# Rows of the activation table 2080 bytes apart instead of 2048, and two small attention tables laid over another

**Profiler page.** How to read it: one execution, slowest core, us unless ns; L and a number is a source line. 1 busy time by engine, 2 the same in 40 slices (tenths; PEclk the granted TensorE clock), 3 DMA queues, 4 the chain that set the end, 5 groups by cost and what they waited for, 6 DMA issues and landing times.

```text
span 2794.9 us, 38959 instructions
## 1 busy us (share of the span) xinstructions
PE 2778.7 (99%) x14898; PEld 2386.6 (85%) x14898; DVE 1822.0 (65%) x2878; ACT 1411.6 (51%) x2001; POOL 747.6 (27%) x411
## 2 busy tenths in 40 slices
PE   9999999999999999999999999999999999999998
PEld 7888888888888888888888888888888888999886
DVE  6567666877777655555555555566777876555555
ACT  5455654455555544454444444546655555444454
POOL 0012200388888888810000000001202111000000
PEclk9999999999999999999999999999999999999999
DMA  8654478877777777777777777766665556666664
GB/s 274 210 166 131 152 254 307 260 190 189 189 192 189 191 189 189 189 219 224 211 220 224 212 238 229 226 211 188 187 182 158 159 152 192 189 187 188 189 197 157
DMA packets 199017, 559.01 MB, mean 200 GB/s; under 512 B 53344, under 2 KB 69872, under 8 KB 195888
## 3 DMA queue, kind: packets, MB, share of 16 engines
q1 hardware_dynamic: 161744, 556.04, 64.9%
q0 software_dynamic: 36944, 0.41, 2.7%
q10 hardware_dynamic: 144, 0.07, 0.0%
HBM read 535.32 MB, written 21.12 MB: 199 GB/s over the span
## 4 chain that ended last, share of the span: by engine, by line
PE 95%; DVE 2%; ACT 1%; DMA 1%; issue 1%; SPq 0%; POOL 0%; DVEq 0%; ACTq 0%
PE bank L544 94%; PE bank L556 1%; DVE wlo L955 1%; ACT whi L1719 1%; DMA raw<-in_w_dk 0%; DMA VV<-in_xT 0%; ACT aX L1719 0%; ACT L1719 0%; DVE QKb L958 0%; DMA c_scratch<-cT 0%; DVE AT L1220 0%; DVE HB L958 0%; DVE lbs L1229 0%; ACT scr L1719 0%; ACT DD L1719 0%
## 5 line engine op out<-in xcount | busy, mean ns | idle before, releaser
L955 DVE TENSOR_TENSOR wlo<-raw,whi 128x1024 fp32r<-128x1024 f32 (+1 forms) x965 | 1193.6, 1238 | 850.6 <-ACT whi L1719 847.3
L1719 ACT ACTIVATE whi<-raw 128x1024 fp32r<-128x1024 f32 (+1 forms) x967 | 1018.3, 1056 | 999.4 <-PE bank L544 987.7
L544 PE MATMUL bank<-aX,whi 128*128 128x512 f32 (+1 forms) x4000 | 967.4, 391 | 0.0
L544 PE MATMUL bank<-whi,aX 128*128 128x512 f32 x2944 | 910.5, 390 | 1.1 <-ACT whi L1719 0.6
L544 PEld LDWEIGHTS bank<-aX,whi 128*128 128x128 f32 (+1 forms) x4000 | 728.1, 188 | 142.2 <-issue 3.7
L1679 POOL DMA_INDIRECT gate_scratch<-gate,place x256 | 588.9, 2300 | 249.3 <-DMA gate_scratch<-HB 170.0
L544 PEld LDWEIGHTS bank<-whi,aX 128*128 128x128 f32 x2944 | 552.4, 188 | 119.1 <-DVE aX L958 1.9
L544 PE MATMUL bank<-wlo,aX 128*128 128x512 f32 x1472 | 571.7, 389 | 1.5 <-DVE wlo L955 1.4
L544 PEld LDWEIGHTS bank<-aX,wlo 128*128 128x128 f32 (+1 forms) x3984 | 513.1, 191 | 21.1 <-issue 0.5
L544 PE MATMUL bank<-aX,wlo 128*128 128x256 f32 (+1 forms) x3984 | 529.2, 283 | 0.1
L544 PEld LDWEIGHTS bank<-wlo,aX 128*128 128x128 f32 x1472 | 276.2, 188 | 59.8 <-DVE wlo L955 3.1
(11 more groups left out here) (233 smaller groups left out, 1908.2 us busy)
## 6 DMA issues: line engine op xcount, KB each, us to landing
raw<-in_w_down SPq DMA_DIRECT2D x256, 512.0 KB
raw<-in_w_up SPq DMA_DIRECT2D x256, 512.0 KB
raw<-in_w_in SPq DMA_DIRECT2D x176, 512.0 KB
raw<-in_w_out SPq DMA_DIRECT2D x32, 512.0 KB
gate_scratch<-HB SPq DMA_DIRECT2D x16, 1024.0 KB, 7.5
raw<-in_w_pq SPq DMA_DIRECT2D x32, 512.0 KB
raw<-in_w_o SPq DMA_DIRECT2D x32, 512.0 KB
raw<-in_w_pg SPq DMA_DIRECT2D x32, 512.0 KB
```

Source lines behind the costliest of these rows:

```text
L544: return e.matmul(o, lhsT, rhs, start=start, stop=stop, skip_group_check=True)
L955: e.tensor_tensor(wlo[:, s, 0:n], raw[:, r, 0:n], whi[:, s, 0:n].bitcast(F32), ALU.subtract).then_inc(s_lo, 1)
L1719: return e.activation(o, i, f, **k)
```

**Timings so far.**

- median of 3 runs: 2796.41 us (2795.93 to 2796.8)
- profiled execution: 2796.8 us, span 2794.9 us
- TensorE matmul busy: 2778.7 us, 99%
- TensorE weight load busy: 2386.6 us, 85%
- VectorE, ScalarE, GpSimd busy: 1822.0, 1411.6, 747.6 us
- mean granted TensorE clock: 0.998 of full speed
- the chain that ended last: TensorE 95%, VectorE 2%, ScalarE 1%, DMA 1%, issue 1%

**Computes.**

```python
xn = rms_norm(h, attn_norm_gain[layer])
proj = xn @ w_in[layer]                       # 2048 x 6160
...
u = jnp.take(expert_down, ec, axis=0)         # PEER: down and up, 16384 x 2048 each
hdn = jax.nn.gelu(jnp.einsum('ted,td->te', u, xc))
vsel = jnp.take(expert_up, ec, axis=0)
return jnp.einsum('te,ted->td', gc * hdn, vsel)
...
h = rmsnorm(x, norm_mix_g[i])
u = h @ w_in[i]                               # second block: 2048 x 12288
```

**Change tried.** The rows of `aX` are put 520 values (2080 bytes) apart instead of 512 (2048 bytes), so that row k begins at 32 k modulo 128 bytes of the first one; the table grows by 512 bytes on each partition. The ring and the buffer of the up projection keep their shape and lie in the same memory. The tables `cT` (16 x 256) and `fbr` (16 x 1) lose memory of their own and are laid over `EB`, the exponentials of the attention heads, which begins in the place where `fbr` began, moved by those 512 bytes. No instruction is added or taken away.

```diff
@@ -17,6 +17,7 @@
 NEG = -1.0e30
 EPS = 1e-6
 UNIT = 1024
+AROW = 520
 NRAW = 4
 NSPL = 3
 LAG = 2
@@ -182,7 +183,8 @@
     raw = alloc(ctx, "raw", [128, NRAW, UNIT])
     whi = alloc(ctx, "whi", [128, NSPL, UNIT], F32R)
     wlo = alloc(ctx, "wlo", [128, NSPL, UNIT], F32R)
-    aX = alloc(ctx, "aX", [128, 16, 512], F32R)
+    aXs = alloc(ctx, "aX", [128, 16 * AROW], F32R)
+    aX = aXs[:, :].rearrange("p (k c) -> p k c", k=16)
     ident = small[:, 0:128]
     iota = small[:, 128:256]
 
@@ -202,9 +204,8 @@
     MB = alloc(A, "MB", [128, 4, 384])
     rt = alloc(A, "rt", [128, 4, 256])
     fgs = alloc(A, "fgs", [128, 4, 256])
-    fbr = alloc(A, "fbr", [16, 1])
-    cT = alloc(A, "cT", [16, 256])
     EB = alloc(A, "EB", [128, 6, 384])
+    cT, fbr = EB[0:16, 0, 0:256], EB[0:16, 1, 0:1]
     PB = alloc(A, "PB", [128, 6, 384])
     dn = alloc(A, "dn", [128, 6, 6])
     ones = alloc(A, "ones", [128, 256])
@@ -253,8 +254,8 @@
     CD = hb(31616, 1024).rearrange("p (b h n) -> p b h n", b=2, h=2)
     GT = gate[:, :, :].rearrange("p t (h n) -> p t h n", h=8)
     zeros = hb(29568, 2048)
-    gbuf = aX[:, 8:16, :].rearrange("p a c -> p (a c)").rearrange("p (i n) -> p i n", i=2)
-    wring = aX[:, 0:8, :]
+    gbuf = aXs[:, 8 * AROW:8 * AROW + 4096].rearrange("p (i n) -> p i n", i=2)
+    wring = aXs[:, 0:4096].rearrange("p (a c) -> p a c", a=8)
     NW = 8
     E_.close()
 
@@ -410,7 +411,7 @@
             return mD[:, kt // 2 + kt % 2 * 4, :]
         if name == "fox":
             return mF[:, kt, :]
-        return aX[:, mix_row(kt) if name == "mix" else kt, :]
+        return aX[:, mix_row(kt) if name == "mix" else kt, 0:512]
 
     PLACE = {(kind, pair): q for q, (kind, pair, _) in enumerate(PAIRS)}
     DONE = [q for t in HEAD_TICKS for q, _, _, phase in HEADS[t] if phase == "D"]
@@ -472,12 +473,12 @@
                 e.dma_start(X[:, 1, :], I["x"][:, D:2 * D]).then_inc(s_x[1], 16)
             if u == 11:
                 e.dma_start(attc[:, :], I["att"]).then_inc(s_att, 16)
-                e.dma_start(fbr[:, :], I["forget_bias"]).then_inc(s_att, 16)
+                e.dma_start(fbr, I["forget_bias"]).then_inc(s_att, 16)
             now = u - NRAW - NSPL + 1
             if now == G["fg", 0].end + 1:
 
                 w.wait_ge(s_fc, 2)
-                e.dma_start(c_d, cT[:, :]).then_inc(s_cd, 16)
+                e.dma_start(c_d, cT).then_inc(s_cd, 16)
                 w.wait_ge(s_cd, 16)
                 e.dma_start(CB[:, :, :].rearrange("p h c -> p (h c)"),
                             c_d.rearrange("h c -> (h c)").unsqueeze(0).to_broadcast([128, 4096])).then_inc(s_cb, 16)
@@ -701,7 +702,7 @@
                     kt = 8 * j + k
                     ready(kt)
                     if high:
-                        last = mm(o, whi[:, s, k * 128:k * 128 + 128], aX[:, row(kt), :], kt == 0, final and k == 7)
+                        last = mm(o, whi[:, s, k * 128:k * 128 + 128], aX[:, row(kt), 0:512], kt == 0, final and k == 7)
                     else:
                         last = mm(o[:, 256:512], wlo[:, s, k * 128:k * 128 + 128], aX[:, row(kt), 0:256], False, False)
             last.then_inc(s_mm, 1)
@@ -1266,7 +1267,7 @@
                 tt(fm, fm, fu, ALU.subtract).then_inc(s_fc, 1)
                 w.wait_ge(s_fc, 1)
                 w.wait_ge(s_one, 1)
-                e.tensor_tensor_scan(cT[:, :], ones[0:16, :], fm, 0.0, ALU.mult, ALU.add).then_inc(s_fc, 1)
+                e.tensor_tensor_scan(cT, ones[0:16, :], fm, 0.0, ALU.mult, ALU.add).then_inc(s_fc, 1)
             if SQ0 <= u < SQ0 + 4:
                 t, g = (u - SQ0) // 2, 2 * ((u - SQ0) % 2) + 1
                 w.wait_ge(s_x[t], 16)
@@ -1435,7 +1436,7 @@
         evacuated(RF)
         tt(fz, banks[b][0:16, 0:256], rowsR[0:16, :], ALU.mult).then_inc(s_free[b], 1)
         evacuated(g.fills[0])
-        e.tensor_scalar(fz, fz, fbr[:, 0:1], None, ALU.add).then_inc(s_fz, 1)
+        e.tensor_scalar(fz, fz, fbr, None, ALU.add).then_inc(s_fz, 1)
         w.wait_ge(s_fz, 1)
         e.tensor_scalar(fm, fz, 0.0, None, ALU.min).then_inc(s_fz, 1)
         steps(g)
```

**Forecast.** The prediction took TensorE to bound the kernel, with 95% of the chain of waits on it. It summed 2796.4 + 79 (further lines for `aX` rows) - 2.4 (EB on a line) = 2873 us, range 2788 to 2884.

**Outcome.** New time over old: 1.0078, so slower.

| | before | after |
|---|---|---|
| median | 2796.42 us (2795.93 to 2796.8, 4 runs) | 2818.4 us (2818.2 to 2819.17, 4 runs) |
| ratio after/before | | 1.0078, 95% interval 1.0066 to 1.0091 |
| profiled execution, span | 2796.8 us, 2794.9 us | 2819.17 us, 2817.2 us |
| TensorE matmul busy | 2778.7 us | 2801.7 us |
| granted TensorE clock | 0.998 | 0.998 |

The kernel is 22.0 us slower. TensorE's matmul time grew by 23.0 us; VectorE and ScalarE kept theirs (1821.1 and 1411.3 us), and so did the clock.

What follows compares the result with a forecast made beforehand.

Steps and rivals of the forecast that it cites:

- the cost that was named, a further line of the row itself: Matmuls streaming `aX` rows: a row beginning off a 128-byte line touches one more line, 13.3 ns each, 79 us in all.
- TensorE bounds it, no instruction is added, only addresses move: Whole kernel: the chain of waits lies 95% on TensorE; the change moves only the addresses that TensorE reads.
- Six transposes of EB at 135 ns against four of DD at 110 ns show a fifth line at 25 ns: Attention-head transposes: a stationary operand off the lines costs 25 ns more, for touching five lines in place of four.
- the 2.4 us: Gain from putting EB on a line: 16 head pairs times 6 transposes times 25 ns, all on the path.
- A row off a line touches one more line, 13.3 ns, three rows in four, 7936 matmuls: 79 us: Matmuls with `aX` as moving operand: three rows in four pay a further line, 79 us, all on TensorE's path.
- If only the 512-column matmuls pay, 2834 us: Matmuls streaming `aX`: milder case, only the 512-column ones pay for a further line, kernel at about 2834 us.
- `aX` as the stationary operand is hidden under 512 moving columns: Matmuls with `aX` stationary: a 135 ns load fits into the 228 ns of the stream, so no cost.
- The rival of no change, a further line read in idle time of the port: `aX` streams: the 32 extra columns are idle port time, only EB's gain stays, 2794 us; within 0.2% had chance 0.33.
- The rival in which equal places cost and unequal ones give time back: `aX` matmuls: different starts in a line return part of 13 ns, 2740 us or less; faster had chance 0.10.

**Why the prediction had the direction and not the size.**

**The main cause.** The kernel went from 2796.4 to 2818.4 us because the change moved the rows of `aX` against the weights, the other operand that TensorE reads at the same time. While one matmul streams its moving operand, the weights of the next are loaded. When the two begin a multiple of 512 bytes apart, as in all projections of the kernel before (called the same place here), a 512-column matmul settles at 226.7 ns and a 256-column one at 120.0 ns, with means of 228.4 and 119.5 ns; with the weights in their place and the rows of `aX` 2080 bytes apart, each row 32 bytes further on, the means were 232.9 and 119.2 ns, and 512-column matmuls with `aX` as the stationary operand went from 227.0 to 232.7 ns. That it is the difference, and not where a row begins, was shown by moving operands by 32 bytes: with all rows of `aX` moved alone the kernel took 2811.5 us, and with the weights moved as well the old paces came back exactly, at 2800.0 us, the last 3.6 us being projections whose activations had not been moved along.

**The sum, as measured.** Start by start over the whole trace, the 3968 512-column matmuls that stream a row of `aX` lost 16.4 us, the 256-column ones gained 1.9 us, and the 1344 matmuls outside the up projection that have `aX` as the stationary operand lost 7.7 us, 5.7 ns each. Together that is 22.2 us, against the 22.0 us by which the kernel slowed.

How the loss divides between the single places and their changing from row to row is not settled. With all rows at 0, 32, 64 or 96 bytes from the weights' place the kernel took 2796.4, 2811.5, 2795.8 and 2825.4 us, in the mean 10.9 us over the first. But the changed kernel has eight places modulo 256 bytes, and a row 128 bytes further is not the same: where `aX` is stationary, its rows at 0 and 128 gave 230.0 and 233.9 ns, those at 64 and 192 gave 233.4 and 229.3 ns; where `aX` streams, 512 columns averaged 230.7 ns for rows at 0 to 96 and 235.1 ns for rows at 128 to 224. So the other 11 us need not come from the changing. An estimate for `aX` as the stationary operand: the constant runs give 227.0, 233.2, 233.3 and 234.2 ns for the first four places, the changed kernel itself 233.9, 233.0, 229.3 and 233.4 ns for the others, in the mean 232.2 ns, 5.2 of the 5.7 ns lost. That neighbours count too is seen in the row at 0, 230.0 ns among others and 227.0 ns among its like.

**Step by step.** The kernel became slower, as was thought likeliest, and its time lies in the range; but the cost that was named, a further line of the row itself, did not show, so the direction came out by luck. It was also right that the change reaches the time through the pace of the matmuls on `aX`.

- "TensorE bounds it, no instruction is added, only addresses move": right. The whole loss is TensorE's pace at a granted clock of 0.998 before and after, and with the rows of `aX` put back and the overlay of the small tables kept the kernel took 2796.37 us.
- "Six transposes of EB at 135 ns against four of DD at 110 ns show a fifth line at 25 ns": wrong, and this was the step from which the rest was built. EB begins on a line after the change and the six still take 0.81 us. Start by start, the transposes of EB behind the first follow at 109 ns, as those of DD do; the first takes 165 ns, and its weight load begins only 2 to 3 ns before it, while DD's first was loaded under the matmul ahead of it. The 0.81 us runs from end to end and has that late start in it. An average over six hid one late load. Nothing is saved there, and the 2.4 us never existed.
- "A row off a line touches one more line, 13.3 ns, three rows in four, 7936 matmuls: 79 us": wrong in the mechanism, and so in size. In the changed kernel rows on a line took 230.0 to 234.1 ns at 512 columns and those off it 228.5 to 238.3 ns, so being on a line does not decide; the 256-column matmuls did not slow down at all (119.5 to 119.2 ns); and with all rows at 64 modulo 128, every row off a line, the kernel took 2795.8 us. In the place of a further line stands the distance to the weights loaded at the same time; the matmuls that stream `aX` lost 14.5 us by it instead of 79.
- "If only the 512-column matmuls pay, 2834 us": nearer, but still one line for each; they paid 4.5 ns in the mean, not 13.3 ns for three in four.
- "`aX` as the stationary operand is hidden under 512 moving columns": wrong. Its load fits in time, but it slows the stream beside it by 5.7 ns, 7.7 us in all, a term that the sum had at nothing.
- The rival of no change, a further line read in idle time of the port, fits the run with all rows at 64, but not those at 32 (2811.5 us) and 96 (2825.4 us). The rival in which equal places cost and unequal ones give time back was right for one thing alone: 256-column matmuls take 115.7 to 116.7 ns with rows at 64 or 32 and 119.5 ns at 0. The 512-column ones lose more than that, except at 64.

The Trainium skill, "SBUF — State Buffer", section "Who interferes with whom", gives TensorE two read ports, one for the moving operand and one for the weight load, and calls them independent; it also says that TensorE never waits on anyone. This case differs: in the kernel with all projection weights and `aX` at 32, twelve matmuls beside loads from tiles at 32 took 2.72 us and the next twelve, beside loads from tiles at 0, took 2.80 us. The slow ones begin with a matmul that still computes with the old stationary operand and only has the new one loading beside it. The measurement decides: a matmul's pace does depend on the load beside it, by 6 ns in 227.

**What stays open.** The runs show that the difference of the two places decides, and that for a moving operand 64 is cheap and 96 dear. They do not show what in the two reads collides, or why an unequal place makes 256 columns faster and 512 slower. Distances that are multiples of 512 bytes cost nothing; the traces fit a pattern that repeats after 256 bytes and speak against one that repeats after 128, but no run held all rows at 128 to 224. The 128-column transposes showed no effect: those of EB took 109 ns with EB 32 bytes off the identity's place, before, and level with it, after.

**What to carry to other kernels.**

In a stretch that TensorE bounds, let the moving rows and the stationary tiles begin a multiple of 512 bytes apart, row after row; padding a row pitch to spread the starts cost 22 us here, 0.8%. Being on a 128-byte line is not what counts: both operands 32 bytes off it kept the full pace, and a row 128 bytes from the weights' place, on a line, was as slow as one 32 bytes from it (233.9 and 233.1 ns in the changed kernel, `aX` stationary). When an average over a few short instructions is to carry a price, read the starts one by one first: one late load among six looked like a rate.

**What the runs showed of the hardware that was not expected.**

- A matmul's pace depends on where the next weights lie: 226.7 ns (512 columns, float32r) beside a load that begins a multiple of 512 bytes from the stream, 233 to 234 ns beside one that differs by 32 or 96 bytes throughout.
- A constant difference of 64 bytes made the pair of a 512-column and a 256-column matmul faster than equal places, 229.3 + 115.7 = 345.0 ns against 347.9 ns, though it slowed matmuls with `aX` stationary from 227.0 to 233.3 ns. The kernel's time came out equal, 2795.8 us. It matters which operand is ahead: a stationary row 192 bytes on, which is 64 bytes behind modulo 256, took 229.3 ns, as the moving row 64 bytes ahead did.
- Even at its best the 512-column matmul takes 226.7 ns and the 256-column one 120.0 ns, some 13.3 ns over their columns at 2.4 GHz (213.3 and 106.7 ns). The Trainium skill, "TensorE: Matmul & The Clock Gate", section "Wait — 56ns, not 53.3ns?", has columns plus about 2.5 ns for back-to-back matmuls at full clock, 215.7 ns at 512 columns. For these float32r matmuls, each with a weight load beside it, the trace shows more, and 256-column ones beside an unequal load (115.7 ns) show that part of it can be had back.
- The pace of single matmuls can settle into a pattern: with all rows 32 bytes from the weights' place 234.2, 230.8, 235.0, 233.3 ns over and over, and with rows 2112 bytes apart 231.7, 231.7, 232.5, 230.8 ns from the fifth matmul on. With rows 2080 bytes apart none repeats exactly within 16.
